# Hybrid GLA/Hyena layer: adaLN strips later in the second block, and the last six w_out units by token tile

## What was changed

Three things. In the second block the four strips stand two pieces later or more (AFTER[1]), its token turns and columns move from piece 7 to piece 9 (on VectorE too, MOD_AT), and the strip after them moves into the third block. Of `w_out`, six units instead of three are taken by token tile; four units (the last two of `w_out`, the first two of the feed-forward) have their high parts in a buffer of their own, `hi_w`. At the junction behind them, VectorE and ScalarE finish the first token tile (`gain`, square, root, `scaled`) ahead of the last quarter of the second, and the second feed-forward unit is cut there and no longer among the transposes.

```diff
--- before.py
+++ after.py
@@ -64,6 +64,7 @@
         raw = at("raw", O_RAW, [P, RING, 1024])
         lo = at("lo", O_RAW, [P, RING, 1024], f32r)
         hi = at("hi", O_HI, [P, 4, 1024], f32r)
+        hi_w = at("hi_w", O_RC + 16 * KB, [P, 4, 1024], f32r)
         hi_end = at("hi_end", O_M + 16 * KB, [P, 2, 1024], f32r)
 
         a2raw = at("a2raw", O_A2, [P, 2, 1024])
@@ -309,6 +310,13 @@
 
 
 
+        NW = 6
+        IN_HI_W = [NM - 2, NM - 1, NM, NM + 1]
+
+        def high_of(uu):
+
+            return hi_w[:, IN_HI_W.index(uu), :] if uu in IN_HI_W else hi[:, uu % 4, :]
+
         RESULTS = [(0, 0, 1024), (0, 1024, D), (1, 0, 1024), (1, 1024, 1536), (1, 1536, D)]
         KF = FFN // P
 
@@ -340,10 +348,11 @@
 
 
         AFTER = [{3: "a", 5: "xa", 7: "at", 8: "a", 9: "c"},
-                 {0: "a", 1: "a", 3: "a", 5: "a", 7: "tc", 10: "a"}]
-        AFTER += [{0: "a", 1: "t", 3: "a", 5: "a", 7: "c", 10: "a"} for _ in range(NB - 4)]
+                 {2: "a", 4: "a", 6: "a", 8: "a", 9: "tc"},
+                 {0: "a", 1: "at", 3: "a", 5: "a", 7: "c", 10: "a"}]
+        AFTER += [{0: "a", 1: "t", 3: "a", 5: "a", 7: "c", 10: "a"} for _ in range(NB - 5)]
         AFTER += [{0: "a", 1: "t", 3: "a", 5: "a", 7: "c"}, {6: "s"}]
-        MOD_AT = 7
+        MOD_AT = [0, 9] + [7] * (NB - 2)
         FILT_AFTER = [{}, {0: 0, 2: 1, 4: 2, 6: 3}] + [{}] * (NB - 2)
         SPEC_AFTER = {0: 0, 1: 1, 2: 2, 3: 3, 4: 4, 6: 5, 8: 6, 11: 7}
         LR_AFTER = {3: 0, 4: 1, 5: 2}
@@ -352,7 +361,8 @@
 
         def nth_unit(b, idx):
 
-            return 4 * (b + 1) + (b > 1) + sum(AFTER[b].get(i, "").count("a") for i in range(idx))
+            return 4 + sum(what.count("a") for b_ in range(b + 1) for i, what in AFTER[b_].items()
+                           if b_ < b or i < idx)
 
         def piece(b, idx):
 
@@ -600,9 +610,11 @@
             def cut_high(uu):
 
                 act.wait_ge(*arrival(uu))
-                if uu >= 4:
+                if uu in IN_HI_W:
+                    act.wait_ge(ev_dve, N_GRP["p"][-1] + 1)
+                elif uu >= 4:
                     unit_done(act, uu - 4)
-                nc.scalar.activation(hi[:, uu % 4, :], raw[:, slot_of(uu), :], ACT.Copy
+                nc.scalar.activation(high_of(uu), raw[:, slot_of(uu), :], ACT.Copy
                                      ).then_inc(hi_done, 1)
 
             def rows(b):
@@ -810,20 +822,21 @@
 
             nc.scalar.activation(st[:, 38:39], eps[:, 0:1], ACT.Sqrt)
             cut_high(NM)
+            cut_high(NM + 1)
             act.wait_ge(j_dve, 3)
             link(w_square(0, 1, 14))
             act.wait_ge(j_sum, 1)
             root(18, 14, st[:, 16:17]).then_inc(j_act, 1)
             act.wait_ge(w_half, 2)
             quarter(1, 1024, 15).then_inc(w_sq, 1)
+            act.wait_ge(j_x, 1)
+            link(x_square(0, 0, D, 22))
+            root(24, 22, eps[:, 0:1]).then_inc(j_act, 1)
             act.wait_ge(mm_done, NM)
             quarter(1, 1536, 38).then_inc(w_sq, 1)
             act.wait_ge(w_sq, 3)
             act.wait_ge(j_sum, 2)
             root(19, 38, st[:, 17:18]).then_inc(j_act, 1)
-            act.wait_ge(j_x, 1)
-            link(x_square(0, 0, D, 22))
-            root(24, 22, eps[:, 0:1]).then_inc(j_act, 1)
             act.wait_ge(j_x, 2)
             x_square(1, 0, 1024, 23).then_inc(j_act, 1)
             act.wait_ge(j_x, 3)
@@ -841,7 +854,7 @@
                 nc.scalar.activation(evt2[:, j % 4, :], bank(4 + j % 4)[:, 0:256], ACT.Identity,
                                      bias=modc[:, 5, j:j + 1], scale=modc[:, 4, j:j + 1]
                                      ).then_inc(n_act, 1)
-                if j in (1, 5, 9):
+                if j in (5, 9):
                     cut_high(NM + 1 + j // 4)
 
 
@@ -1090,7 +1103,7 @@
 
             def cut_low(uu):
                 V.tensor_tensor(lo[:, slot_of(uu), :], raw[:, slot_of(uu), :],
-                                hi[:, uu % 4, :].bitcast(f32), SUB).then_inc(lo_done, 1)
+                                high_of(uu).bitcast(f32), SUB).then_inc(lo_done, 1)
 
             def unit_low(uu):
 
@@ -1136,10 +1149,10 @@
                         dve.wait_ge(ada_cols, NB + 1)
                         shift(8)
                     if b < NB - 1:
-                        if idx == MOD_AT:
+                        if idx == MOD_AT[b]:
                             columns(b + 1)
-                        if idx in (MOD_AT + 1, MOD_AT + 2):
-                            features(b + 1, idx - MOD_AT - 1)
+                        if idx in (MOD_AT[b] + 1, MOD_AT[b] + 2):
+                            features(b + 1, idx - MOD_AT[b] - 1)
 
             def evac(n):
                 kind, i, cnt = GROUPS[n]
@@ -1342,13 +1355,18 @@
             dve.wait_ge(s_x1, 16)
             dve.wait_ge(j_dve, 3)
             gain(0, 0, 1024)
+            gain(0, 1024, D).then_inc(j_x, 1)
             dve.wait_ge(w_sq, 2)
             add_part(17, 15, st[:, 17:18]).then_inc(j_sum, 1)
             gated_quarter(1024)
-            gain(0, 1024, D).then_inc(j_x, 1)
+            unit_low(NM + 1)
+            dve.wait_ge(j_act, 2)
+            link(V.reciprocal(st[:, 26:27], st[:, 24:25]))
+            scaled(0, 0).then_inc(f_dve, 1)
+            scaled(0, 1)
             dve.wait_ge(w_sq, 3)
             gated_quarter(1536)
-            dve.wait_ge(j_act, 2)
+            dve.wait_ge(j_act, 3)
             link(V.reciprocal(st[:, 21:22], st[:, 19:20]))
             dve.wait_ge(j_dve, 4)
             gain(1, 0, 1024).then_inc(j_x, 1)
@@ -1359,15 +1377,11 @@
             link(V.tensor_tensor(modc[:, 4, :], bank(0)[:, 0:KD], col1[:, B_SC2:B_SC2 + KD], ADD))
             V.scalar_tensor_tensor(modc[:, 4, :], modc[:, 4, :], 1.0, col1[:, N_FFN:N_FFN + KD], ADD,
                                    MUL).then_inc(j_mod, 1)
-            dve.wait_ge(j_act, 3)
-            link(V.reciprocal(st[:, 26:27], st[:, 24:25]))
             dve.wait_ge(j_act, 4)
             add_part(37, 23, EPS).then_inc(j_sum, 1)
-            scaled(0, 0).then_inc(f_dve, 1)
             dve.wait_ge(j_act, 5)
             dve.wait_ge(j_sum, 3)
             add_part(37, 36, st[:, 37:38]).then_inc(j_sum, 1)
-            scaled(0, 1)
             dve.wait_ge(j_act, 6)
             link(V.reciprocal(st[:, 27:28], st[:, 25:26]))
             scaled(1, 0).then_inc(j_xn, 1)
@@ -1379,12 +1393,13 @@
                 link(V.tensor_copy(hx2[:, pair, 0:256], e))
                 V.tensor_tensor(hx2[:, pair, 256:512], e, hx2[:, pair, 0:256].bitcast(f32), SUB
                                 ).then_inc(n_dve, 1)
-                if m in (1, 3, 5):
+                if m in (3, 5):
                     unit_low(NM + 1 + m // 2)
 
             def low_at(uu, it=None, per=16):
                 dve.wait_ge(hi_done, (uu + 1) if it is None else it * per + (uu + 1))
-                cut_low(uu)
+                V.tensor_tensor(lo[:, uu % RING, :], raw[:, uu % RING, :],
+                                hi[:, uu % 4, :].bitcast(f32), SUB).then_inc(lo_done, 1)
 
             def gate_up(it, j):
 
@@ -1603,11 +1618,12 @@
                              stop=(m == 3), tile_position=(0, 32 * q))
                 return ins
 
-            def high_products(b, uu, kq, feat, k, first):
+            def high_products(b, uu, kq, feat, k, first, w_h=None):
 
                 for t in range(2):
                     c0 = 256 * kq + P * t
-                    mm(bank(b + t), hi[:, uu % 4, c0:c0 + P], feat[:, k, :], start=first, stop=False)
+                    mm(bank(b + t), (hi[:, uu % 4, :] if w_h is None else w_h)[:, c0:c0 + P],
+                       feat[:, k, :], start=first, stop=False)
 
             def low_products(b, uu, kq, feat, k, last):
 
@@ -1620,7 +1636,7 @@
             def token_products(b, feat, t, k, uu, c0, first, last):
 
                 h_, l_ = feat[:, k, P * t:P * (t + 1)], feat[:, k, 256 + P * t:256 + P * (t + 1)]
-                w_h, w_l = hi[:, uu % 4, c0:c0 + 512], lo[:, slot_of(uu), c0:c0 + 512]
+                w_h, w_l = high_of(uu)[:, c0:c0 + 512], lo[:, slot_of(uu), c0:c0 + 512]
                 mm(bank(b), h_, w_h, start=first, stop=False)
                 mm(bank(b), h_, w_l, start=False, stop=False)
                 return mm(bank(b), l_, w_h, start=False, stop=last)
@@ -1838,20 +1854,20 @@
                         filter_pair(FILT_AFTER[b][idx])
                     if b == 2 and idx in SPEC_AFTER:
                         spectrum(SPEC_AFTER[idx])
-            for uu in range(NKV, NM - 3):
+            for uu in range(NKV, NM - NW):
                 unit(uu)
                 for n in steps_at(uu):
                     if "p" in STEPS[n][3]:
                         step(n)
 
-            for uu in range(NM - 3, NM):
+            for uu in range(NM - NW, NM):
                 pe.wait_ge(lo_done, uu + 1)
                 for s_ in range(2):
                     ins = token_products(4 + s_, mer, 0, UNITS[uu][3], uu, 512 * s_, False,
```

(9 more changed lines are left out.)

## The computation

```python
def modulation(cond, w_ada, b_ada):
    m = jax.nn.silu(cond) @ w_ada + b_ada
    return jnp.split(m, 6, axis=-1)

sh1, sc1, g1, sh2, sc2, g2 = modulation(c[:, None, :], w_ada[layer], b_ada[layer])
csh1, csc1, cg1, csh2, csc2, cg2 = modulation(c_ctx, w_ada[layer], b_ada[layer])
hc = rmsnorm(ctx, norm_pre_mix[layer]) * (1.0 + csc1) + csh1
s_f, s_b = context_states(hc, ...)      # keys and values of the context, from w_in
hx = rmsnorm(x, norm_pre_mix[layer]) * (1.0 + sc1) + sh1
x = x + g1 * rmsnorm(mixer(hx, s_f, s_b, GRID_W, mix_p), norm_post_mix[layer])   # ends in @ w_out
hx = rmsnorm(x, norm_pre_ffn[layer]) * (1.0 + sc2) + sh2
x = x + g2 * rmsnorm(swiglu(hx, ffn_gate[layer], ffn_up[layer], ffn_down[layer]), norm_post_ffn[layer])
```

## Baseline

| | |
|---|---|
| median of 3 runs | 1647.66 us (1646.72 to 1648.83) |
| profiled execution, its own time | 1644.38 us |
| profiled execution, span | 1642.6 us |
| TensorE busy | 1605.4 us (98%) |
| VectorE busy | 1087.7 us (66%) |
| ScalarE busy | 747.7 us (46%) |
| chain that ended last | TensorE 92%, VectorE 3%, DMA 3%, issue 1% |

### Its profile

One profiled execution on the slowest core, in us unless ns is written; L12 is line 12 of the kernel. 1 busy time (PEld: TensorE's weight loads), 2 busy tenths in 40 slices (PEclk: granted clock), 3 DMA queues, 4 the chain that ended last, 5 costly groups with the idle time before them and its releaser, 6 DMA issues.

```text
span 1642.6 us, 22553 instructions
## 1 busy us (share of the span) xinstructions
PE 1605.4 (98%) x8556; PEld 1312.7 (80%) x8556; DVE 1087.7 (66%) x1296; ACT 747.7 (46%) x899; POOL 80.0 (5%) x155
## 2 busy tenths in 40 slices
PE   6899999999999999999998999999999999999998
PEld 4466677888888888888887888888888888888886
DVE  3667787678778658778876666666666555555556
ACT  5432326643543334444445555554455544444444
POOL 0011020000000000100010000000000000000000
PEclk9999999999999999999998999999999999999999
DMA  9989968666566768977795677777776566566553
GB/s 330 334 295 331 326 209 282 190 203 188 175 213 205 238 194 267 285 229 229 265 325 180 205 240 233 232 240 232 235 238 202 190 186 200 191 192 193 192 193 125
DMA packets 264497, 378.26 MB, mean 230 GB/s; under 512 B 14145, under 2 KB 223404, under 8 KB 262764
## 3 DMA queue, kind: packets, MB, share of 16 engines
q1 hardware_dynamic: 243008, 297.57, 57.1%
q0 software_dynamic: 20528, 79.43, 14.2%
q10 hardware_dynamic: 892, 0.33, 0.1%
HBM read 373.09 MB, written 4.19 MB: 230 GB/s over the span
## 4 chain that ended last, share of the span: by engine, by line
PE 92%; DVE 3%; DMA 3%; issue 1%; ACT 0%; ACTq 0%; SPq 0%; DVEq 0%
PE ps L1610 39%; PE ps L1616 19%; PE ps L1624 8%; PE ps L1626 8%; PE ps L1625 8%; PE ps L1550 1%; DMA a2k<-in_w_ada 1%; PE ps L1540 1%; PE ps L1787 1%; PE ps L1779 1%; DMA ada_raw<-in_w_ada 1%; DVE acck L1024 1%; DVE lo L1092 1%; PE ps L1748 1%; PE ps L1760 0%
## 5 line engine op out<-in xcount | busy, mean ns | idle before, releaser
L1092 DVE TENSOR_TENSOR lo<-raw,hi 128x1024 fp32r<-128x1024 f32 x480 | 583.0, 1222 | 329.5 <-ACT hi L855 247.5
L1610 PE MATMUL ps<-hx,hi 128*128 128x512 f32 x1408 | 443.9, 397 | 2.1 <-DVE hx L1380 1.3
L855 ACT ACTIVATE hi<-raw 128x1024 fp32r<-128x1024 f32 x252 | 266.8, 1060 | 317.0 <-PE ps L1616 203.9
L605 ACT ACTIVATE hi<-raw 128x1024 fp32r<-128x1024 f32 x228 | 241.0, 1060 | 296.9 <-PE ps L1616 180.2
L1610 PE MATMUL ps<-hxc,hi 128*128 128x512 f32 x1088 | 346.8, 400 | 0.0
L1616 PEld LDWEIGHTS ps<-hx,lo 128*128 128x128 f32 x1408 | 264.8, 188 | 62.6
L1616 PE MATMUL ps<-hx,lo 128*128 128x256 f32 x1408 | 276.9, 278 | 0.0
L1616 PEld LDWEIGHTS ps<-hxc,lo 128*128 128x128 f32 x1088 | 204.4, 188 | 48.2
L1610 PEld LDWEIGHTS ps<-hx,hi 128*128 128x128 f32 x1408 | 214.8, 189 | 3.9 <-issue 1.6
L1616 PE MATMUL ps<-hxc,lo 128*128 128x256 f32 x1088 | 213.9, 278 | 0.0
L1610 PEld LDWEIGHTS ps<-hxc,hi 128*128 128x128 f32 x1088 | 166.4, 189 | 9.3 <-issue 7.1
(11 more groups left out here) (300 smaller groups left out, 1618.4 us busy)
## 6 DMA issues: line engine op xcount, KB each, us to landing
raw<-in_w_in SPq DMA_DIRECT2D x160, 512.0 KB, 4.5
a2raw<-in_w_ada POOLq DMA_DIRECT2D x96, 512.0 KB, 5.3
raw<-in_ffn_gate SPq DMA_DIRECT2D x88, 512.0 KB, 4.6
raw<-in_ffn_up SPq DMA_DIRECT2D x88, 512.0 KB, 4.5
raw<-in_ffn_down SPq DMA_DIRECT2D x88, 512.0 KB, 4.5
ada_raw<-in_w_ada SPq DMA_DIRECT2D x64, 512.0 KB, 9.6
a2k<-in_w_ada POOLq DMA_DIRECT2D x32, 512.0 KB, 6.2
raw<-in_w_out SPq DMA_DIRECT2D x32, 512.0 KB, 5.1
```

The costliest lines, as they stand in the source:

```text
L605: nc.scalar.activation(hi[:, uu % 4, :], raw[:, slot_of(uu), :], ACT.Copy).then_inc(hi_done, 1)
L855: nc.scalar.activation(hi[:, slot, :], raw[:, uu % RING, :], ACT.Copy).then_inc(hi_done, 1)
L1092: V.tensor_tensor(lo[:, slot_of(uu), :], raw[:, slot_of(uu), :], hi[:, uu % 4, :].bitcast(f32), SUB).then_inc(lo_done, 1)
L1610: mm(bank(b + t), hi[:, uu % 4, c0:c0 + P], feat[:, k, :], start=first, stop=False)
```

## Expected

The prediction took TensorE, 98% busy, to bound the kernel, so only gaps could shrink: 1.4 (second block) + 0.5 + 0.3 (junction) = 2.2 us, 1647.7 - 2.2 = 1645.5 us. It gave 8 in 10 for 1642.3 to 1648.0.

## Measured

Change in run time: -0.23%.

| | before | changed |
|---|---|---|
| median of 14 runs each | 1646.96 us | 1643.46 us |
| ratio | | 0.9977 (95%: 0.9970 to 0.9984) |
| profiled execution, its own time | 1644.38 us | 1643.43 us |
| span of the profile | 1642.6 us | 1641.7 us |

The changed kernel is faster by 0.23%, about 3.8 us (0.0023 x 1647; the two medians are 3.5 us apart). The two profiles differ by only 0.9 us: the execution profiled before was quicker than each of the 14 runs (1644.38 against a lowest of 1644.41 and a median of 1646.96), that after is a middle one. So times of stages come from the traces, and the whole from the medians.

The account below looks back on a forecast made before the run.

Parts of the forecast that it names:

- The likeliest case: Whole kernel: time the same within 0.2%, at 1645.5 us; chance 0.56.
- the case that the later columns do not hold up the third block: Second to third block: 2 us more come through, so about 1643.5 us; faster was given 0.37.
- The term that was too small by far: Junction before the feed-forward: 0.5 us from the wait before the transposes and 0.3 us from one cut less among them.
- The term for this wait: Junction: the 4.4 us wait before the transposes gets 0.5 us shorter, through earlier gains and square of the second token tile.
- the start of the second tile's gains: Junction, VectorE: about 886.5 instead of 886.69 us, behind `scaled` of the first tile; ScalarE's square at 887.8 instead of 888.26 us.
- The clock falls in the gap as before: Junction: TensorE's clock falls in the wait before the transposes, as in the kernel before; no gain counted.
- The 0.3 us forecast for one cut less among the transposes: Junction, transposes: one weight cut less among them may give 0.3 us.
- The second block: TensorE's 6.0 us of strip waits are filled with work, but new waits leave about 1.4 us.
- 2.7 us come at the second filter pair: Second block: TensorE arrives at about 62.0 us, VectorE finishes the first pair at 64.63 us; some 2.7 us of new wait.
- 2 us at the third block's features: The moved columns meet a loaded VectorE, so the third block's first features come late: an estimated 2 us more.
- the forecast 1.4 us: Second block: what is left of the 6.0 us of strip waits after the new waits, about 1.4 us.
- The other side: Slower side: late VectorE and feed-forward loads released in a burst make TensorE wait some 5 us, 1651.5 us; slower 0.07.

## Review

### Why the prediction was right, and where a step of it missed

**The outcome.** Forecast were 1645.5 us, 2.2 us less, with 1642.3 to 1648.0 as the range; measured were 1643.46 us and a ratio of 0.9977, some 3.8 us less. The direction and the range held. The likeliest case was named as within 0.2%; the ratio lies just beyond. The prediction also named about 1643.5 us for the case that the later columns do not hold up the third block. The measured time agrees with that figure by luck, as the third block was held up (a wait of 1.27 us). The term that was too small by far is that of the junction: 0.8 us forecast, 2.0 us measured.

**The main cause that the runs show is the junction between mixer and feed-forward.** With that part alone the kernel took 0.9988 of the time before (0.9978 to 0.9997), 2.0 us less (0.5 to 3.6). From the start of the column sums to the first transpose of `xn` TensorE takes 7.23 us instead of 8.48 us, in all five kernels with six units by token tile and the new order. Of these 1.25 us, 0.9 us are a shorter wait (3.51 instead of 4.41 us), and 0.35 us are column sums that end sooner (3.72 instead of 4.07 us), as the clock falls later in them; the start of the transposes is set by the chain on VectorE and ScalarE, and that is 1.25 us shorter. Six units instead of three let the first tile of tokens be ready about 4.1 us earlier (18 products of 0.227 us), so that VectorE and ScalarE finish most of it while TensorE is still at the products of the second tile. With three units and the same order the first transpose came 4.07 us later and the kernel took 1.0015 of the time before (1.0005 to 1.0024). Six units with the old order were not run, so how the 1.25 us divide between units and order is not shown.

**The term for this wait was mis-sized: 0.5 us forecast, 1.25 us measured.** The mechanism was as forecast: the end hangs on the second tile's last quarter, which no reordering makes earlier. The step that failed is the start of the second tile's gains. It was put at 886.5 instead of 886.69 us, with VectorE's scalings of the first tile ahead of it. Counted from the start of the column sums, the gains began 2.17 us in, 0.78 us sooner than before (2.95), not 0.2. The scalings do stand there, but they start 0.05 us in and take 1.41 us, and behind them come only one gated quarter and a reciprocal. Before, VectorE had two gated quarters and half a gain of the first tile (1.27 us) in the same place; that this work would be gone from there was left out of the estimate. The other 0.47 us come behind the start of the gains. ScalarE, free of the first tile's square of 1.91 us, follows them after 1.32 instead of 1.57 us, which was foreseen. From there to the transposes it takes 3.74 instead of 3.96 us, as the first tile's scalings no longer stand between.

**"The clock falls in the gap as before" was half right.** It fell in both, but while TensorE was still at the column sums: 2.5 to 3.4 us after their start in all seven traces that have the fall, and they run for 3.7 to 4.5 us. The transposes take 2.82 us before and after. But the clock came back at the first feed-forward product instead of 1.6 us behind it, and the stretch from that product to the seventh transpose took 2.86 instead of 3.60 us, so that the whole junction is 2.0 us shorter in the traces (1.25 + 0.74). The 0.3 us forecast for one cut less among the transposes was given to the wrong cause: over eight traces this stretch is 2.86 us plus about 0.46 of the time that the clock stays at 0.50 in it, 3.60 us with 1.6 us, 3.98 with 2.4 in a kernel that still cuts the second feed-forward unit among the transposes, and 4.12 with 2.7 in one that cuts it ahead of them. So it is not a firm part of the gain. Of the four traces with six units, the new order and a fall, two have the clock back by the first product; in the other two the junction is only 0.7 and 0.9 us shorter than before.

**The second block: the waits came about as forecast, what comes through is not settled.** Forecast: 6.0 us of waits for strips go, 2.7 us come at the second filter pair and 2 us at the third block's features, 1.4 us are left (the terms give 1.3). Measured: the waits for strips go, and 2.44, 1.27 and 0.98 us come; the last, of the first filter pair for the features, was not foreseen. In the trace of a kernel with only the strips moved, whose clock did not fall there, the stretch from the columns of the second to those of the fourth block is 2.4 us shorter (62.55 against 64.96 us), of which 0.6 us are given back by 233 us. In the trace of the whole change the clock fell behind the wait of 2.44 us, and only 0.8 us were left, which the stretch up to the sums near 235 us took back (119.16 against 118.22 us). That fall cost about 1.6 us (64.16 - 62.55). The prediction priced the gap as idle time alone, and this is the step that it missed here. With only the strips moved the kernel took 1.0000 of the time before (0.9991 to 1.0009): the forecast 1.4 us lie at the edge of that interval, and the middle of it is nothing. Ten of these eleven runs had a lower mean clock (0.992 to 0.994) than the profiled one (0.995). That would explain why the median shows nothing of the trace's gain; where their clock fell was not measured.

**The other side did not come.** The second four feed-forward loads are issued in a burst, from 883.0 us on and within 2.5 us (before from 875.8 us on, over 8.6 us), but they made TensorE wait nowhere: the first wait for cut weights behind the junction, 0.79 us, is as long as before (0.78).

**Open.** The junction explains 2.0 of about 3.8 us. Junction and strips, each alone, add up to 0.9988, the whole measured 0.9977; of the 1.8 us between whole and junction, the intervals leave anything from 0 to over 3 us, and the strips alone are worth 1.5 us at most. Making the filter pairs wait less on top of the whole change gave 0.9970 (0.9959 to 0.9981), which points to the waits in the second block being worth something, without proving it.

The clock may carry a part of the gain that no trace shows. The median run of the kernel before has a mean clock of 0.993 (32 runs; 0.994 in 12 others), with only the strips moved 0.994, with the junction alone 0.995, and with the whole change 0.996; the profiled execution before has 0.995. A step of 0.002 or 0.003 up to 0.996 is, as an estimate, 7 to 10 us less time at the lower level in a run of 1645 us (0.003 x 1645 / 0.5 = 9.9), while the two traces, at 0.995 and 0.996, differ by much less. Where the clock falls in a middling run of the kernel before, and whether the change prevents it, stays open.

### What to carry to other kernels

At the end of a stage whose last products serve two tiles, give the last products by tile, as many as the other engines need to finish the first tile meanwhile (here six units, 8.2 us of products of the second tile); fewer, with an order made for more, cost 2.5 us instead of giving 2. Before a load wait is filled with work, ask what that work waits for next: here 4.7 us of new waits took the place of 6.8 us (6.0 for strips, 0.8 for the fourth filter pair). And a wait of 2 to 3 us on TensorE can have two prices, its own and the clock behind it; the second is not the same in every execution, and it is small where the next step waits for a load or another engine anyway.

### What the hardware showed that was not expected

- In the second block the granted clock fell to 0.50 behind a wait of 2.44 us (the whole change), of 2.96 us (the junction alone) and of 3.52 us (three units), and stayed at 1.00 behind waits of 2.40 us (only the strips moved) and of 2.99 and 3.04 us (before). The first of these falls cost 1.6 us. The second cost 0.1 us, as the next wait for a load became shorter by as much (1.58 instead of 3.04 us).
- At the junction it fell during the column sums, products of one column each, in seven of eight traces, and not in the trace where 128-column products of the identity followed them.
- Runs of one kernel with a lower mean clock are slower. Of 32 runs of the kernel before, the 3 with a mean clock of 0.992 took 1649.9 us on average, the 14 with 0.993 took 1647.4, and the 15 with 0.994 or 0.995 took 1646.3 us. The profiled executions lie up to 3.1 us under their kernel's median (1643.24 against 1646.33) and up to 2.3 us above it (1651.78 against 1649.53), as much as the change itself is worth.
- Half the clock did not mean twice the time where another engine set the pace: with the clock kept up by identity products the 12 transposes took 1.99 instead of 2.82 us, but only 0.25 us came through.
